# Multi-head attention inputs: q projected with the rotated columns first, one sum per norm group

### What does this kernel compute?

```python
def rmsnorm(x, g):
    xf = x.astype(jnp.float32)
    y = xf * lax.rsqrt(jnp.mean(xf * xf, axis=-1, keepdims=True) + EPS)
    return (y * g.astype(jnp.float32)).astype(x.dtype)

# D_MODEL 1024, SEQ 512, CTX_LEN 256, DEPTH 2, 4 heads, NOPE_DIM 128, ROPE_DIM 64, Q_RANK 256, KV_RANK 128
q = (rmsnorm(q_lat, qc_g) @ w_q_up).reshape(b, n, MLA_HEADS, QK_DIM)
kv = (rmsnorm(kv_lat, kvc_g) @ w_kv_up).reshape(b, n, MLA_HEADS, NOPE_DIM + V_DIM)
q_nope = rmsnorm(q[..., :NOPE_DIM], qn_g)
q_rope = rmsnorm(q[..., NOPE_DIM:], qr_g)
k_nope = rmsnorm(kv[..., :NOPE_DIM], kn_g)
v = kv[..., NOPE_DIM:]
...
q_rope = apply_axial_rope(q_rope, cos[:, None, :], sin[:, None, :])
```

### Which lines change?

The columns of the q weights are reordered outside of the timed kernel, so that the 256 rotated columns of all heads come first and the other 512 behind them. TensorE projects them as 256 and 512 columns instead of 384 and 384. VectorE sums the squares of each norm group directly, in three sums (rotated q, the rest of q, k), and the three small additions of partial sums go away. ScalarE takes three roots for a tile instead of two, reading the sums directly. VectorE takes one reciprocal for both parts of q, as before, and multiplies q in two parts instead of one; each part has its own count on the semaphore. GpSimd waits for the first part alone, TensorE's transposes of q for both.

```diff
             for t in range(qtok(L)):
-                pool.wait_ge(q_nm[L], t + 1)
+                pool.wait_ge(q_nm[L], 2 * t + 1)
...
-                src = qn[t % 2][:].rearrange("p (h f) -> p h f", h=HEADS)[:, :, NOPE:HQ]
+                src = qn[t % 2][:, 0:ROPES].rearrange("p (h f) -> p h f", h=HEADS)
...
-                for half in range(2):
-                    cols = slice(2 * HQ * half, 2 * HQ * (half + 1))
+                for a, b in ((0, ROPES), (ROPES, HEADS * HQ)):
...
-                    pe.wait_ge(q_nm[L], t + 1)
+                    pe.wait_ge(q_nm[L], 2 * t + 2)
...
-            def root_parts(t, kind, a, b):
-
-                act.wait_ge(b_ms[L], parts(L, t, kind))
-                x = part_rms[:, t % 2, a:b]
-                act.activation(x, x, ACT.Sqrt, bias=eps, scale=1.0 / NOPE).then_inc(b_rt[L], 1)
+            def root_part(t, kind):
+
+                c = 4 * KINDS.index(kind)
+                act.wait_ge(b_sum[L], sections(L, t, kind))
+                act.activation(part_rms[:, t % 2, c:c + 4], part_sums[:, t % 2, c:c + 4], ACT.Sqrt, bias=eps,
+                               scale=1.0 / (ROPE if kind == "rope" else NOPE)).then_inc(b_rt[L], 1)
...
                 if t < qtok(L):
-                    root_parts(t, "q", 0, 12)
+                    root_part(t, "rope")
+                    root_part(t, "nope")
...
-                root_parts(t, "k", 12, 16)
+                root_part(t, "k")
...
-                    sums(t, "q", 0, 12, q_sq[L])
-                    x, y = (z[:, m, 0:12].rearrange("p (h g) -> p h g", g=3) for z in (part_sums, part_rms))
-                    dve.tensor_tensor(y[:, :, 0:2], x[:, :, 0:1].to_broadcast([P, HEADS, 2]), x[:, :, 1:2].to_broadcast([P, HEADS, 2]),
-                                      ALU.add)
-                    dve.tensor_tensor(y[:, :, 2:3], x[:, :, 2:3], x[:, :, 2:3], ALU.add).then_inc(b_ms[L], 1)
-                sums(t, "k", 12, 20, kn[m])
-                dve.tensor_tensor(part_rms[:, m, 12:16], part_sums[:, m, 12:20:2], part_sums[:, m, 13:20:2],
-                                  ALU.add).then_inc(b_ms[L], 1)
+                    dve.wait_ge(b_sq[L], parts(L, t, "q"))
+                    sums(t, "rope", q_sq[L][:, 0:ROPES], ROPE)
+                    sums(t, "nope", q_sq[L][:, ROPES:HEADS * HQ], NOPE)
+                dve.wait_ge(b_sq[L], parts(L, t, "k"))
+                sums(t, "k", kn[m][:], NOPE)
                 if t < qtok(L):
-                    inverse(t, "q", 0, 12)
+                    inverse(t, "rope", "nope")
                     Job(JOB[("q", t), L]).taken(dve)
-                    x = qn[m][:].rearrange("p (g f) -> p g f", f=ROPE)
-                    r = part_rms[:, m, 0:12].unsqueeze(2).to_broadcast([P, 12, ROPE])
-                    dve.tensor_tensor(x, x, r, ALU.mult).then_inc(q_nm[L], 1)
-                inverse(t, "k", 12, 16)
+                    for n, (a, b) in enumerate(((0, ROPES), (ROPES, HEADS * HQ))):
+                        x = qn[m][:, a:b].rearrange("p (h f) -> p h f", h=HEADS)
+                        r = part_rms[:, m, 4 * n:4 * n + 4].unsqueeze(2).to_broadcast([P, HEADS, (b - a) // HEADS])
+                        dve.tensor_tensor(x, x, r, ALU.mult).then_inc(q_nm[L], 1)
+                dve.wait_ge(b_sum[L], sections(L, t, "k"))
+                inverse(t, "k", "k")
```

More of the change, by code:

```diff
@@ L176, in build @@
     lat_ss = sb("lat_ss", [P, 3, TOK])
-    part_sums = sb("part_sums", [P, 2, 20])
-    part_rms = sb("part_rms", [P, 2, 16])
+    part_sums = sb("part_sums", [P, 2, 12])
+    part_rms = sb("part_rms", [P, 2, 12])
     warm = sb("warm", [P, 8])
@@ L344, in parts, with sections @@
         return 2 * t + (1 if kind == "q" else 2) if t < nq else nq + t + 1
+    def sections(L, t, kind):
+        nq = qtok(L)
+        return 3 * t + 1 + KINDS.index(kind) if t < nq else 2 * nq + t + 1
     def halves(L, t, kind):
@@ L363, in build @@
     LAT_SQ = [3 * qtok(L) + 2 * (TOK - qtok(L)) for L in range(DEPTH)]
+    KINDS = ("rope", "nope", "k")
+    ROPES = HEADS * ROPE
     ROLES = ("pool", "gate_c", "conv_in", "gate_b")
@@ L753, in project_q @@
                 job.open(pe)
-                for half in range(2):
-                    cols = slice(2 * HQ * half, 2 * HQ * (half + 1))
+                for a, b in ((0, ROPES), (ROPES, HEADS * HQ)):
                     for kk in range(2):
-                        last = mm3(job.ps(512 * half, 512 * half + 2 * HQ), ql, (slice(None), kk, tsl), slot(c0 + C_HD + kk),
-                                   (slice(None), cols), kk == 0, kk == 1)
+                        last = mm3(job.ps(512 - ROPES + a, 512 - ROPES + b), ql, (slice(None), kk, tsl), slot(c0 + C_HD + kk),
+                                   (slice(None), slice(a, b)), kk == 0, kk == 1)
                 job.filled(last)
@@ L776, in turn @@
                 if t < qtok(L):
-                    pe.wait_ge(q_nm[L], t + 1)
+                    pe.wait_ge(q_nm[L], 2 * t + 2)
                     for h in range(HEADS):
-                        pe.transpose(job.ps(P * h, P * (h + 1)), qn[t % 2][:, HQ * h:HQ * h + NOPE], ident[:])
+                        pe.transpose(job.ps(P * h, P * (h + 1)), qn[t % 2][:, ROPES + NOPE * h:ROPES + NOPE * (h + 1)], ident[:])
                 pe.wait_ge(k_nm[L], t + 1)
@@ L1144, in stats @@
                     job.ready(act)
-                    src = job.ps().rearrange("p (b c) -> p b c", b=2)[:, :, 0:2 * HQ]
+                    src = job.ps(512 - ROPES, 512 - ROPES + HEADS * HQ)
                     if t:
-                        act.wait_ge(b_sum[L], parts(L, t - 1, "q"))
-                    act.activation(q_sq[L][:].rearrange("p (b c) -> p b c", b=2), src, ACT.Square).then_inc(b_sq[L], 1)
+                        act.wait_ge(b_sum[L], sections(L, t - 1, "nope"))
+                    act.activation(q_sq[L][:], src, ACT.Square).then_inc(b_sq[L], 1)
                     if t > 1:
@@ L1151, in stats @@
                         act.wait_ge(b_rot[L], 5 * t - 5)
-                    job.last_read(act.activation(qn[t % 2][:].rearrange("p (b c) -> p b c", b=2), src, ACT.Copy))
+                    job.last_read(act.activation(qn[t % 2][:], src, ACT.Copy))
                 job = Job(JOB[("kv", t), L])
@@ L1562, in _, with sums, inverse @@
                         ins.then_inc(mod_done, 1)
-            def sums(t, kind, a, b, tile):
-                dve.wait_ge(b_sq[L], parts(L, t, kind))
-                dve.tensor_reduce(part_sums[:, t % 2, a:b], tile[:].rearrange("p (g f) -> p g f", f=ROPE), AX.X,
+            def sums(t, kind, src, width):
+                c = 4 * KINDS.index(kind)
+                dve.tensor_reduce(part_sums[:, t % 2, c:c + 4], src.rearrange("p (g f) -> p g f", f=width), AX.X,
                                   ALU.add).then_inc(b_sum[L], 1)
[L1569 to L1574, removed]
+            def inverse(t, first, last):
+                x = part_rms[:, t % 2, 4 * KINDS.index(first):4 * KINDS.index(last) + 4]
+                dve.wait_ge(b_rt[L], sections(L, t, last))
                 dve.reciprocal(x, x).then_inc(b_rc[L], 1)
-                dve.wait_ge(b_rc[L], parts(L, t, kind))
+                dve.wait_ge(b_rc[L], parts(L, t, "k" if last == "k" else "q"))
             def normed(t):
@@ L1581, in normed @@
                 if t < qtok(L):
-                    sums(t, "q", 0, 12, q_sq[L])
-                    x, y = (z[:, m, 0:12].rearrange("p (h g) -> p h g", g=3) for z in (part_sums, part_rms))
-                    dve.tensor_tensor(y[:, :, 0:2], x[:, :, 0:1].to_broadcast([P, HEADS, 2]), x[:, :, 1:2].to_broadcast([P, HEADS, 2]),
-                                      ALU.add)
-                    dve.tensor_tensor(y[:, :, 2:3], x[:, :, 2:3], x[:, :, 2:3], ALU.add).then_inc(b_ms[L], 1)
-                sums(t, "k", 12, 20, kn[m])
-                dve.tensor_tensor(part_rms[:, m, 12:16], part_sums[:, m, 12:20:2], part_sums[:, m, 13:20:2],
-                                  ALU.add).then_inc(b_ms[L], 1)
+                    dve.wait_ge(b_sq[L], parts(L, t, "q"))
[3 more added lines that the diff above has]
+                sums(t, "k", kn[m][:], NOPE)
                 if t < qtok(L):
-                    inverse(t, "q", 0, 12)
+                    inverse(t, "rope", "nope")
                     Job(JOB[("q", t), L]).taken(dve)
-                    x = qn[m][:].rearrange("p (g f) -> p g f", f=ROPE)
-                    r = part_rms[:, m, 0:12].unsqueeze(2).to_broadcast([P, 12, ROPE])
-                    dve.tensor_tensor(x, x, r, ALU.mult).then_inc(q_nm[L], 1)
-                inverse(t, "k", 12, 16)
+                    for n, (a, b) in enumerate(((0, ROPES), (ROPES, HEADS * HQ))):
[4 more added lines that the diff above has]
+                inverse(t, "k", "k")
                 job = Job(JOB[("kv", t), L])
-                r = part_rms[:, m, 12:16].unsqueeze(2).to_broadcast([P, HEADS, NOPE])
+                r = part_rms[:, m, 8:12].unsqueeze(2).to_broadcast([P, HEADS, NOPE])
```

(3 more changed lines are left out.)

### Where does the old version spend its time?

One profiled execution on the slowest core, in us unless ns is written; L12 is line 12 of the kernel. 1 busy time (PEld: TensorE's weight loads), 2 busy tenths in 40 slices (PEclk: granted clock), 3 DMA queues, 4 the chain that ended last, 5 costly groups with the idle time before them and its releaser, 6 DMA issues.

```text
span 1485.0 us, 20621 instructions
## 1 busy us (share of the span) xinstructions
PE 1426.0 (96%) x7932; PEld 1232.6 (83%) x7932; DVE 1019.6 (69%) x1546; ACT 520.3 (35%) x819; POOL 81.2 (5%) x139
## 2 busy tenths in 40 slices
PE   6999799999999999999999998989999999999998
PEld 4788688888888888888888888878898888888887
DVE  5587978769976667666766678788758555655555
ACT  4351766233322121122212224466435322323321
POOL 0023600000000000000000000350000000000000
PEclk9999999999999999999999999999999999999999
DMA  9732001322642343334334321301022222322323
GB/s 386 281 129 72 1 31 56 127 75 98 225 154 92 110 140 113 95 118 128 113 99 127 115 69 55 116 15 43 15 72 100 100 99 89 104 89 85 112 95 133
DMA packets 42983, 158.62 MB, mean 107 GB/s; under 512 B 5168, under 2 KB 6576, under 8 KB 41776
## 3 DMA queue, kind: packets, MB, share of 16 engines
q1 hardware_dynamic: 42928, 157.87, 31.7%
HBM read 155.76 MB, written 2.10 MB: 106 GB/s over the span
## 4 chain that ended last, share of the span: by engine, by line
PE 75%; DVE 15%; ACT 4%; issue 3%; DMA 2%; SPq 0%; DVEq 0%; ACTq 0%
PE ps L673 58%; PE ps L622 4%; PE ps L624 4%; PE ps L623 4%; DVE ada_out L1327 2%; DVE w_lo L1316 2%; DVE tmp L1405 1%; DMA ada_step<-in_w_step 1%; DVE H_lo L1414 1%; PE ps L824 1%; DMA w_raw<-in_w_main 1%; DVE part_sums L1567 1%; DVE ss L1394 1%; PE ps L636 1%; PE ps L843 1%
## 5 line engine op out<-in xcount | busy, mean ns | idle before, releaser
L673 PE MATMUL ps<-H_hi,w_hi 128*128 128x512 f32 (+1 forms) x1280 | 450.7, 352 | 8.5 <-DVE tmp L1520 2.9
L673 PE MATMUL ps<-H_lo,w_hi 128*128 128x512 f32 (+1 forms) x1280 | 449.4, 351 | 0.0
L673 PE MATMUL ps<-H_hi,w_lo 128*128 128x512 f32 (+1 forms) x1280 | 449.0, 351 | 0.0
L1007 ACT ACTIVATE w_hi<-w_raw 128x1024 fp32r<-128x1024 f32 x180 | 187.5, 1054 | 426.6 <-PE ps L673 371.3
L673 PEld LDWEIGHTS ps<-H_hi,w_hi 128*128 128x128 f32 x1280 | 243.7, 190 | 42.8 <-issue 7.1
L673 PEld LDWEIGHTS ps<-H_hi,w_lo 128*128 128x128 f32 x1280 | 243.7, 190 | 31.9
L673 PEld LDWEIGHTS ps<-H_lo,w_hi 128*128 128x128 f32 x1280 | 243.8, 190 | 31.3
L1427 DVE SCALAR_TENSOR_TENSOR X<-ps,mod,X 128x512 f32<-128x512 f32 (+1 forms) x296 | 180.8, 645 | 112.5 <-PE ps L673 85.2
L1316 DVE TENSOR_TENSOR w_lo<-w_raw,w_hi 128x1024 fp32r<-128x1024 f32 x180 | 222.6, 1247 | 35.8 <-ACT w_hi L1007 35.0
L673 PE MATMUL ps<-inner_hi,w_hi 128*128 128x512 f32 (+1 forms) x528 | 188.1, 356 | 3.5 <-DVE w_lo L1316 1.6
L673 PE MATMUL ps<-inner_lo,w_hi 128*128 128x512 f32 (+1 forms) x528 | 187.2, 355 | 0.0
(11 more groups left out here) (195 smaller groups left out, 1855.7 us busy)
## 6 DMA issues: line engine op xcount, KB each, us to landing
w_raw<-in_w_main SPq DMA_DIRECT2D x182, 512.0 KB, 3.2
ada_raw<-in_w_ada SPq DMA_DIRECT2D x73, 512.0 KB, 4.1
ada_step<-in_w_step SPq DMA_DIRECT2D x7, 2048.0 KB, 14.7
X<-in_x SPq DMA_DIRECT2D x2, 1024.0 KB, 6.8
cb<-in_cvec SPq DMA_DIRECT2D x2, 1024.0 KB, 7.2
out_x<-X SPq DMA_DIRECT2D x8, 256.0 KB, 4.5
rtab<-in_rope SPq DMA_DIRECT2D x4, 384.0 KB, 7.2
X<-in_ctx SPq DMA_DIRECT2D x2, 512.0 KB, 7.9
```

The costliest lines, as they stand in the source:

```text
L673: ins = pe.matmul(job.ps(a, b), ww[:, wsl], xx[:, xk, a:b], start=first and n == 0, stop=last and n == 2)
L1007: act.activation(w_hi[c % 4][:], w_raw[c % 2][:], ACT.Copy).then_inc(chunk_hi, 1)
```

### What were the times without the change?

| what | value |
|---|---|
| time before, median of 3 | 1488.14 us (1485.03 to 1489.3) |
| the profiled execution | 1486.81 us, span 1485.0 us |
| busy share of the span: TensorE, VectorE, ScalarE, GpSimd | 96%, 69%, 35%, 5% |
| busy from 147 to 189 us (the stage in layer 0, 42 us): TensorE, VectorE, ScalarE, GpSimd | 32.64, 38.45, 30.77, 26.40 us |
| busy from 966 to 1008 us (a stretch with the stage in layer 1, 42 us): the same | 35.31, 35.71, 25.88, 18.97 us |

### What was predicted before the run?

VectorE, almost without a gap, carries the chain between projections and scores; dropping three additions, less an added sum and the split, saves 0.25 us for most of ten tiles, about 2.2 us: 1485.9 us, 8 in 10 between 1482.5 and 1490.

### Faster or slower?

Change in run time: -0.45%.

The kernel after took 1480.42 us (median of 4, 1479.06 to 1483.5) against 1488.09 before (median of 4): a ratio of 0.9955, 95% interval 0.9939 to 0.997. Run once more beside 21 runs of the kernel before, it took 1482.52 us (8 runs) against 1486.61: 0.9971, interval 0.9961 to 0.9982. The two comparisons put the gain at 0.45 and 0.29%, 7.7 and 4.1 us; their intervals overlap.

What follows compares the result with a forecast made beforehand.

Steps and rivals of the forecast that it cites:

- the waiting additions: VectorE between projections and scores: the first small addition holds the chain 0.48 us, about half looking like waiting for GpSimd.
- the loop that limits the gain: k's projection waits for the previous tile's PSUM slot; k's sum moves only to about 168.4, giving 5.75 us a tile.
- 0.25 us a tile: Net saving for most of ten tiles with a q, more where an addition waits longer for GpSimd; 2.2 us in all.
- The reason given for the first tile: First tile with a q: its multiply is held by GpSimd anyway, so it saves nothing.
- ScalarE's third root: One more root a tile, about 0.2 us, falling into gaps except behind the last tile, where ScalarE leads the chain.
- The split: VectorE's multiply of q in two parts: costs about as much as the added sum, estimated at 0.07 us.
- The way to the other side: GpSimd's early rotation holds the multiply's second part, 0.73 us in each of ten tiles: 1493.2 us; slower given 0.07.

### Why was the prediction wrong?

The prediction was 1485.9 us, within 0.3% of before, from a gain of 2.2 us; it was 1480.42, and 1482.52 in the second comparison, at the lower end of the range from 1482.5 to 1490. The direction was right, and so were the waiting additions and the loop that limits the gain. The size of the gain was not: in the trace the stage in which q, k and v are made, in both layers together, is 4.77 us shorter.

**The main cause.** Small two-input additions on VectorE, which summed pieces into norm groups, waited until GpSimd's running instruction ended, and they stood in the chain that sets the end. With the additions of the old kernel made by a one-input reduce and nothing else changed, they fell from means of 260 to 410 ns to 161 and 170 ns, and the kernel took 1481.97 us against 1486.61, as short as the full change in the same comparison (1482.52). With the column order and the split multiply alone and the additions kept it took 1486.4 us. So the gain comes from taking the additions out of GpSimd's way.

**The step that failed: 0.25 us a tile.** The prediction saw that half of an addition looked like a wait for GpSimd, and then took the saving from one tile in the middle of layer 0. It counted 0.25 us for most of the ten tiles with a q, more where an addition waits longer, nothing for the first and little for the last, 2.2 us. By the start of VectorE's last step on each tile's v, the six tiles of layer 0 saved 0.19, 0.49, 0.38, 0.37, 0.39 and 0.39 us, and those of layer 1 0.27, 0.48, 0.52, 0.41, 0.62 and 0.13 us, together about 4.7 us. Of the 2.5 us that were missed, 1.2 lie in the eight tiles with a q behind the first (3.4 us), 0.5 in the first tiles, and 0.75 in the two tiles of layer 1 that have no q and were not counted. The largest saving, 0.62, is in one of these: its k addition ran 0.65 us beside GpSimd. The per-shape means of all additions in both layers, which would have given 3.8 us of waiting, were not summed. The reason given for the first tile, that its multiply is held by GpSimd anyway, did not hold either: with the additions gone and q multiplied in one part, the first tile of layer 0 saved 1.09 us, since the multiply then came ahead of GpSimd's long addition; and in layer 1 the first multiply of the old kernel was not held at all (0.96 us).

**The limit.** It said that the sum of k could move up only until the square of k is there, since the projection waits for the PSUM slot of the tile before, and that a tile would then take 5.75 us. This loop did become the chain, at 5.64 us instead of 6.03. The term was 0.1 us too long. ScalarE's third root, put at 0.2 us, took 0.28 to 0.31; behind the last tile of layer 0 it stood in the chain, as was said, but that tile saved 0.39 us all the same.

**The split.** Splitting the multiply was put at about 0.07 us a tile, 0.7 us in all. With the multiply put back into one part, the stages were 2.08 us shorter still and the kernel took 1478.47 us. In the tiles where GpSimd holds neither the one part nor the two, the split cost 0.02 to 0.05 us; 1.9 us lie in the first two tiles of each layer, where it is waiting: over the unhindered 424, 680 and 958 ns of the three multiplies, the two parts lost 2.7 us in both layers, the single one 0.96 (by their means, 552 and 819 ns against 1031 in layer 0, 705 and 680 against 1089 in layer 1). So the 4.77 us are three things. Additions that do not wait are worth 4.0 us, and the split gives back 2.1. The remaining 2.8 us are the difference between additions as reduces and no additions at all; the column order changed with it and was not tried apart.

**The way to the other side.** It was feared that GpSimd, let go by the first part, would begin rotating before the second part and hold it, in all ten tiles. In the trace of the kernel after the first rotation instruction waited for the second part instead, as the prediction expected: it took 1.13 us on average in layer 0 where it took 0.73 before. What did hold the parts was older GpSimd work, in the first two tiles of each layer, which was not in the prediction: a second two-input instruction is a second chance to be held.

**What stays open.** The first comparison showed 7.7 us, the stages 4.8. The rest was not there in the second, larger comparison (4.1 us), and the same kernel's two traces differ by 3 us in two places where TensorE's granted clock differs: 0.85 against 1.00 in the 20 us behind layer 1's stage, and 0.91 against 1.00 from 1060 to 1080 us. Whether the change has a share in the clock was not tried; in the 20 us before the first place, TensorE was as busy in one trace as in the other, 13.87 and 13.89 us.

### What carries over to other kernels?

A tiny VectorE instruction with two inputs in SBUF, the memory in which these tiles lie, can last as long as what is left of the GpSimd instruction beside it: here 0.65 us where 0.16 is its own. Where both engines share a stage, sum such instructions' time over their unhindered time, in every tile and layer; to be rid of it, use a form with one input (a reduce over pairs) or fold the addition into the sum before it. Splitting a two-input instruction to let GpSimd start early gives GpSimd a gap to take. Here it cost 2.1 us of stage; only while the two-input additions were still there did split and column order together win something, 1.3 us.

### What did the hardware show?

The two-input additions of four columns that made k's sums took 161 to 745 ns in the kernel before, the long ones ending with a GpSimd instruction; the same sums as one-input reduces took 161 to 164 ns with GpSimd at the same work. It goes both ways: GpSimd's first rotation multiply rose from 0.73 to 1.13 us beside the second part of VectorE's multiply, and an addition of GpSimd from 1.02 to 1.61 us beside the multiply in one part. In all these cases the one that came first held the other until it was about through, however short the other is.

The Trainium skill, "SBUF — State Buffer", section "SBUF: two separate sides", calls the pair of ports that VectorE and GpSimd share "an exclusive lock, not a bandwidth split", taken for the whole instruction by whichever starts first, a GpSimd instruction or a VectorE instruction with two SBUF inputs, the latter only against a GpSimd instruction that reads SBUF. The traces agree: 745 against 161 ns for the same addition, beside a GpSimd addition that reads SBUF. The Trainium skill, "SBUF — State Buffer", section "Who interferes with whom", has it that a `tensor_reduce` never contends on this chip; the traces agree there too, with 161 to 164 ns for all twelve of k's sums.
